# Down-projection weight loads of a mixture-of-experts layer issued from ScalarE's queue instead of SyncE's

### What is the reference?

```python
h = modulate(x, shift2, scale2)
logits = (xt @ w_router + b_router).astype(f32)
top_v, top_i = lax.top_k(logits, TOP_K)          # 4 of 32
top_w = jax.nn.softmax(top_v, axis=-1)
...
def expert_block(args):
    tok, e = args
    xb = xt[tok]
    gate = jnp.minimum(xb @ w_gate[e] + b_gate[e], SWIGLU_LIMIT)
    up = jnp.clip(xb @ w_up[e] + b_up[e], -SWIGLU_LIMIT, SWIGLU_LIMIT)
    act = (up + 1.0) * gate * jax.nn.sigmoid(SWIGLU_ALPHA * gate)
    return act @ w_down[e] + b_down[e]           # w_*[e] is 1024 x 1024, f32
...
x = LN(alpha*x + gate2*moe(h))
```

### Which lines change?

The four down weight pieces of an expert are issued by ScalarE at the end of its round, after its sigmoid and, in the round of the last job but one, after the row statistics. The condition (first job of its expert) and the waits for dn_used are the same. SyncE keeps the gate and up pieces and all bias rows.

```diff
@@ block.sync
-            def dn_pieces(e, u):
-                for q in range(DNP):
-                    sp.wait_ge(dn_used, DNP * u + (q + 1))
-                    w_v = w_down[0].rearrange("e (q c p) n -> e q p c n", c=2, p=P)[:, q]
-                    sp.dma_start(ring[GUP + q], w_v[ds(e, 1)].rearrange("a p c n -> p (a c) n")).then_inc(d_dn[q], 16)
...
                             down_row(ed)
-                            dn_pieces(ed, u)
@@ block.scalar
+            def dn_pieces(e, u):
+                for q in range(DNP):
+                    act.wait_ge(dn_used, DNP * u + (q + 1))
+                    w_v = w_down[0].rearrange("e (q c p) n -> e q p c n", c=2, p=P)[:, q]
+                    act.dma_start(ring[GUP + q], w_v[ds(e, 1)].rearrange("a p c n -> p (a c) n")).then_inc(d_dn[q], 16)
+
+            act.wait_ge(moe_clear, 1)
             with act.Fori(0, OUTER) as o4:
...
                                             row_std(T)
                                     act.nop()
                                 act.nop()
+                            now = act.value_load(tab[0:1, ds(u * NC + (NC + J_FIRST), 1)], min_val=0, max_val=1)
+                            with act.If(now > 0):
+                                dn_pieces(act.value_load(tab[0:1, ds(u * NC + (NC + J_E), 1)], min_val=0, max_val=NE - 1), u)
                             act.reg_mov(typ_p, typ_c)
                             act.reg_mov(typ_c, typ_n)
```

### Where does the old version spend its time?

One profiled execution on the slowest core, in us unless ns is written; L12 is line 12 of the kernel. 1 busy time (PEld: TensorE's weight loads), 2 busy tenths in 40 slices (PEclk: granted clock), 3 DMA queues, 4 the chain that ended last, 5 costly groups with the idle time before them and its releaser, 6 DMA issues.

```text
span 2300.9 us, 35458 instructions
## 1 busy us (share of the span) xinstructions
PE 2168.5 (94%) x9927; PEld 1011.6 (44%) x9928; DVE 1023.7 (44%) x1591; ACT 478.9 (21%) x647; POOL 452.8 (20%) x422
## 2 busy tenths in 40 slices
PE   6999999789959999999999899999999999999995
PEld 3544444564534444443443344444444444444442
DVE  2765656657772432534335243433254333222346
ACT  2343347422210111111011111111111111111134
POOL 0011100002321222323122232212213212212212
PEclk9999999889969999999999999999999999999998
DMA  9222320022245776789479999747899647897673
GB/s 352 80 63 76 101 73 19 3 107 87 82 193 186 263 271 221 268 305 393 146 281 399 351 353 402 268 162 252 300 373 345 235 160 261 292 320 247 206 280 130
DMA packets 169785, 512.34 MB, mean 223 GB/s; under 512 B 16815, under 2 KB 51383, under 8 KB 168586
## 3 DMA queue, kind: packets, MB, share of 16 engines
q1 hardware_dynamic: 152290, 468.96, 54.7%
q0 software_dynamic: 15840, 37.45, 7.3%
q10 hardware_dynamic: 1608, 5.29, 0.6%
HBM read 482.08 MB, written 32.51 MB: 224 GB/s over the span
## 4 chain that ended last, share of the span: by engine, by line
PE 87%; DVE 5%; DMA 3%; SPq 2%; issue 2%; ACT 1%; POOLq 0%; POOL 0%; DVEq 0%; ACTq 0%
PE psall L587 27%; PE psall L615 14%; PE psall L591 10%; PE psall L772 9%; PE psall L596 5%; PE psall L619 5%; PE psall L760 3%; PE psall L879 2%; PE psall L873 2%; PE psall L624 2%; DMA arena<-in_w_down_dram 2%; PE psall L656 1%; PE psall L739 1%; SPq L437 1%; DVE arena L1498 1%
## 5 line engine op out<-in xcount | busy, mean ns | idle before, releaser
L587 PE MATMUL psall<-arena 128*128 128x512 f32 x1472 | 645.5, 597 | 23.9 <-issue 18.7
L587 PEld LDWEIGHTS psall<-arena 128*128 128x128 f32 x1472 | 278.6, 191 | 369.2 <-issue 362.5
L615 PE MATMUL psall<-arena 128*128 128x512 f32 x736 | 322.6, 596 | 4.8 <-issue 2.7
L591 PE MATMUL psall<-arena 128*64 128x512 f32 x1152 | 256.1, 595 | 6.2 <-issue 2.5
L1670 DVE STREAM_TRANSPOSE arena<-arena 128x1024 f32<-128x1024 f32 x49 | 61.0, 1246 | 447.4 <-PE psall L587 276.5
L772 PE MATMUL psall<-arena 128*128 128x512 f32 (+1 forms) x560 | 227.1, 562 | 0.0
L615 PEld LDWEIGHTS psall<-arena 128*128 128x128 f32 x736 | 139.2, 191 | 182.6 <-issue 180.8
L1256 ACT COPY arena<-psall 128x512 f32<-128x512 f32 x49 | 28.7, 586 | 729.1 <-PE psall L656 729.1
L1869 DVE COPY arena<-psall 128x512 f32<-128x512 f32 x48 | 33.2, 692 | 310.7 <-PE psall L656 303.0
L1268 ACT ACTIVATE arena<-arena 128x1024 f32<-128x1024 f32 x49 | 51.8, 1057 | 569.3 <-DVE arena L1697 556.0
L1652 DVE TENSOR_TENSOR arena<-psall,arena 32x256 f32<-32x256 f32 (+2 forms) x122 | 78.6, 644 | 195.5 <-PE psall L615 137.5
(11 more groups left out here) (332 smaller groups left out, 2130.4 us busy)
## 6 DMA issues: line engine op xcount, KB each, us to landing
arena<-in_w_gate_dram SPq DMA_DIRECT2D x128, 1024.0 KB
arena<-in_w_up_dram SPq DMA_DIRECT2D x128, 1024.0 KB
arena<-in_w_down_dram SPq DMA_DIRECT2D x128, 1024.0 KB
arena<-in_w_ada_dram SPq DMA_DIRECT2D x16, 1024.0 KB, 5.2
arena<-in_w_ada_dram SPq DMA_DIRECT2D x4, 2048.0 KB, 14.7
arena<-in_x_dram SPq DMA_DIRECT2D x16, 512.0 KB, 6.8
arena<-in_w_in_dram SPq DMA_DIRECT2D x16, 512.0 KB, 4.0
arena<-in_w_out_dram SPq DMA_DIRECT2D x1, 4096.0 KB, 13.8
```

Source lines behind the costliest of these rows:

```text
L587: mm = pe.matmul(ps[2 * g + s], xT[:, k, :], w[:, s * BANK:(s + 1) * BANK], start=(k == 0), stop=(k == KD - 1))
L591: mm = pe.matmul(ps[2 * g][HT * j:HT * j + HT, :], xT[:, k, 0:HT], w[:, j * BANK:(j + 1) * BANK], start=(k == 0), stop=(k == KD - 1), skip ...
L615: mm = pe.matmul(ps[6 + s], aT[:, k, :], w[:, s * BANK:(s + 1) * BANK], start=(k == 0), stop=(k == KD - 1))
```

### How fast was the old version?

| | before |
|---|---|
| time, median of 3 | 2298.77 us (2298.28 to 2299.28) |
| time of the profiled execution, its span | 2300.9 us |
| TensorE busy (PE) | 2168.5 us, 94% |
| ScalarE busy (ACT) | 478.9 us, 21% |
| DMA moved | 512.34 MB, mean 223 GB/s |
| SyncE's queue (q1) | 468.96 MB, 54.7% of 16 engines |
| ScalarE's queue (q10) | 5.29 MB, 0.6% |

### Did it help?

The edit cost 0.58% of the run time.

The changed kernel takes 2312.25 us (median, 2311.24 to 2315.92) against 2298.65 us: 13.6 us more, ratio 1.0058 (95% interval 1.0045 to 1.0071). Forecast were 2307 us, range 2299 to 2320. The profiled execution took 2315.92 us, its span is 2314.2 us, so 13.3 us longer than the span before.

A forecast was written before the change was run, and what follows sets the result against it. TensorE was taken to bound the expert stage, busy almost throughout. Sum: 2298.8 us before, 0 for the middle, 7 for the tail and 1 for ScalarE's copies held behind its issues, giving 2307 us, range 2299 to 2320.

The forecast's parts named there:

- The tail: Round of the last job but one: down pieces leave 34 us later, behind ScalarE's row statistics; kernel ends 7 us later.
- The forecast's last sum: End of the kernel: small down product ends about 2270, turning and copying the last job takes 2.7 us: 2272.5, before 2265.48.
- The middle: Long middle of the expert stage: down pieces start earlier but share the DMA engines; 0, give or take 4 us.
- One microsecond for ScalarE's copies behind its issues: Outside the tail: ScalarE's copies held behind its down piece issues, 1 us added.
- The slip of 4 us: Tail: four issues take ScalarE about 3.3 us, so copy and sigmoid slip by 4 us, hidden under the 7.
- The way to the other side: Whole kernel: 9.0 us of waits and 3 us of issue stalls vanish, tail costs 4: 2291 us; over 0.2% faster 0.07.

### Why was the prediction right in direction and too small?

The main cause of the 13.6 us has two parts of like size. In the round of the last job but one the down pieces leave only behind ScalarE's row statistics, which costs 6 to 7 us. In two stretches in the middle of the expert stage, where the DMA engines are full, a second queue takes half of them whichever piece is urgent. That delays mostly the gate and up pieces that TensorE wants first, and costs about 9 us; about 3 us are gained back at the start.

- **The tail, forecast at 7 us: right.** The step was that the down pieces of the last job but one leave after ScalarE's row statistics, too late to be hidden, and that the small down product, the turning of the last job and its copy wait in line. The traces show 6.0 us (63.52 us before and 69.55 us after, from the sigmoid of the last job but two to the last down product). With this round alone moved the kernel took 2306.01 us against 2298.74, 7.3 us; with this round alone put back in the changed kernel, 2304.9 us against 2312.25. The parts were near too: the last piece was forecast 16 us after ScalarE is done with the statistics (2252.8 to 2269), and it landed 17 us after (2255.6 to 2272.7), beside the output stores. The forecast's last sum, 2270 and 2.7, gives 2272.7 us and not the 2272.5 written there, which changes nothing.
- **The middle, forecast at 0, give or take 4 us: wrong; this is the step that failed.** The prediction saw that down pieces would share the DMA engines with the gate and up backlog, and then took the sharing for neutral, without giving a reason. The bytes are the same, but the order is not. One queue delivered the pieces in the order of use, so that the last one waited for had 1.94 us of work behind it; with two queues, in the same round, the last one waited for was an up piece, and 10.1 us of work were left. TensorE's waits for gate and up pieces rose from 2.7 to 18.7 us, those for down pieces fell by only 4.6. The changed kernel's trace puts 10.3 us on the first stretch and 3.4 on the second; with the down pieces of the last job but one put back the profile has 6.3 and 3.3. The medians put the cost of the queue at 8.9 us.
- **That it is the queue and not ScalarE's lateness** was told apart by leaving all pieces on SyncE's queue but holding the down pieces until the same sigmoid: 2295.97 us, against 2304.9 us with the down pieces in ScalarE's queue and only those of the last job but one put back. The 8.9 us between them are the queue's. Where the DMA engines were full, the last of an expert's gate and up pieces landed 28.9 us after its issue with two queues and 19.6 us after with one, and the last of the four down pieces issued ahead of it 24.2 and 19.3. The Trainium skill, in "DMA: Bandwidth & Descriptors", section "Queues, rings and completion order", says that each DMA engine takes turns between the queues that have work for it, a packet at a time; this trace agrees: from 1230 to 1240 us the two queues moved 2.14 and 1.96 MB, at 53.4% and 49.1% of the engines.
- **One microsecond for ScalarE's copies behind its issues: not seen.** In the middle neither trace lists a wait of TensorE for ScalarE. The slip of 4 us forecast for ScalarE's copy in the tail, which was to hide under the 7, was not seen either: measured from the sigmoid of the last job but two, the copy came at 54.6 us before and at 53.0 us after, and the four issues took 2.4 us and not 3.3.
- **The start was left out.** Before, the first round's down pieces left at 708.34 us, beside the first gather of token rows; the gather's last part took 7.9 us, from 710.65 on, and stands in the chain that ended last, right ahead of TensorE's next product. After, they leave at 720.24, behind it, and the gather is not in that chain. From the second half of the first gate and up product to the second half of the next it takes 36.11 us before and 32.97 after. The three other kernels in which the first pieces leave behind the sigmoid show 32.9 to 33.0, and the kernel with only the last round's pieces moved 36.1, so the 3.1 us are this one delay's.
- **The way to the other side** was that the 9.0 us of waits for down pieces vanish. About half of them did (4.6 us), and were paid more than three times over on the gate and up side (16.0 us).

The bottom line of 2307 us was 5 us short: the middle's 9 us are missing from it, partly hidden by the 3 us of the start that are missing too and by the 1 us that was not seen. That the sum is only 5 us off, and not 9, is luck: the missing terms pull in opposite directions.

### What carries over to other kernels?

Where weights stream through one queue at the full rate of the DMA engines, as in the stretches at 400 GB/s here, that queue's order is a schedule, and a second queue undoes it: count what work is left behind the last piece that is waited for, not only the bytes. Before an issue is moved to a busy engine, look for its rarest and longest round; one round with 34 us of loads and statistics ahead of the issue cost as much here as the rest. Holding back a transfer until it stops competing with an urgent one can gain (3.1 us at the start), but a wait on the landing of others, put on an engine with work of its own, cost far more here than it saved (2335.91 us).

### What did the runs show of the hardware?

TensorE's granted clock fell while it waited for pieces. In the changed kernel from 1760 to 1770 us, after idle stretches of 1.22 and 4.25 us, it was 0.66 of full speed, between the levels of 1.2 and 2.4 GHz, where before it was 1.00 (columns: stretch; PE, PEld, DVE, ACT, POOL busy; PEclk; DMA share; GB/s):

```profile
1760.00:1770.00 10.00, 5.75 (x36) 1.78 (x30) 4.58 (x9) 0.18 (x1) 1.96 (x3) 0.66 0.91 351
```

and of the kernel before:

```profile
1760.00:1770.00 10.00, 8.56 (x27) 3.34 (x28) 1.73 (x5) 1.28 (x1) 3.08 (x3) 1.00 0.53 115
```

A down product of 32 that takes 7.09 us elsewhere took 8.69 us there. The product of eight behind the wait at 1279.15 us took 3.26 us where others took 1.94. At the tail, after waits of 1.67, 1.50 and 1.82 us for the last down pieces, the clock was 0.50 from 2270 to 2280 us, the level of 1.2 GHz, and the eight transposes took 1.98 us in place of 1.10. So a wait for data cost somewhat more here than its length. The share that is due to the clock was not measured by itself.
